# Hybrid decoder trunk on one core: the head norm moved ahead in VectorE's order, gate matmuls two steps later, output-projection pieces in steps 15 to 20

## The chip, the cores and the metric

One core of a Trainium2 chip runs the whole program. The metric is the device time of one execution in microseconds (us); lower is better. The kernel before was timed three times, and its median is 1612.19 us.

## The reference, cut to what matters

Two decoder layers over 272 tokens (16 learned ones and 256 of input) of width 1024, in float32. Each layer normalises its input, projects it once, and splits the result among three mixers that run side by side:

```python
z = rmsnorm(res) @ w_in[l]
u, dq, dk, dv, fq, fk, fv, fg = split(z)
ssm  = glu(gelu(state_space_scan(u)))          # 256 columns: a gate, x * sigmoid(g)
diff = rmsnorm(softmax_1 @ v - lam * softmax_2 @ v) * (1 - lam_init)   # 4 heads of 128
fox  = softmax(q k^T + forget bias) @ v        # 4 heads of 64
res  = res + concat(ssm, diff, fox) @ w_out[l]
res  = res + ffn(rmsnorm(res))                 # layer 0: dense SwiGLU; layer 1: top 2 of 8 experts
```

The change lies in the mixers of both layers. The rest is the same instructions in the same order.

## The kernel before, in words

**Stages.** Layer 0's projection and mixers (to 190 us of the trace), its output projection and dense feed-forward (to about 434 us), layer 1's projection and mixers (to 604 us), its output projection, routing, and from about 645 us a loop over eight expert jobs, which ends the program.

**Order of the work.** Each engine has its own hand-written program, and semaphores tie them together. In the mixers all of them walk through the same 23 steps (`STEPS`, L344; `attention` of each engine: TensorE L608, ScalarE L1321, VectorE L1719). The attention is cut into 18 units (L58): units 0 to 8 belong to the differential heads, units 9 to 17 to the forgetting heads. Unit 0 (and 9) holds the last 16 query rows of all four heads; then each head has one unit of 128 and one of 256 keys. `at(s)` (L355) gives the unit of a step: steps 0 to 8 take units 0 to 8, steps 9 to 11 none, steps 12 to 20 units 9 to 17. The differential head h is finished by its unit 2h+2, the forgetting heads by units 11, 13, 15 and 17.

**What a unit needs.** TensorE computes its scores three steps ahead (`scores`, L538), VectorE masks them and takes the maximum two steps ahead (`unit_scores`, L1680, lines L1687 and L1691), ScalarE takes exp (L1289), VectorE prepares the row scales (`unit_probs`, L1694). For the differential units GpSimd then multiplies the two maps and adds them (L1027 to L1029); for the forgetting units VectorE writes the product itself (L1708). TensorE transposes it (`turn_probs`, L561), ScalarE copies that out of the bank, and behind the last unit of a head TensorE multiplies by the values (`values`, L571).

**The head norm.** ScalarE copies a finished differential head out and squares it (`head_out`, L1308); TensorE averages the squares (`head_norm`, L591, group `hn`); ScalarE takes ln and exp (L1164, L1165) at step s for the head of step s-3; VectorE refines that with four instructions (L1508, L1509, L1511, L1512), of which the second releases the bank, and L1715 writes the head. VectorE's `head_norm` (L1711) runs in steps 5, 7, 9 and 11, as one of the last items of its step.

**State space.** In steps 0 to 7 TensorE sends one tile of inputs (`ssm_in`), VectorE does a scan of it (`ssm_scan`, L1606, from L1616 to L1626; in steps 2 and 5 it also turns the states, to L1637), else GpSimd turns them (`rotate`, L1039, L1046 to L1051); TensorE reads the states two steps later. GpSimd's order is fixed: product of unit 5, of unit 6, rotation 6, product of unit 7, rotation 7, product of unit 8. Step 10 holds the start of the GELU (`GELU_AT`), step 11 its end (`gelu_end`, L1665, with a reciprocal of 544 columns, L1669); the gate `glu` has 16 matmuls on TensorE (L598), four evacuations on ScalarE, all in step 12, and two halves on VectorE (L1672), in steps 13 and 14.

**Banks.** TensorE's results go to groups that take six banks in turn (`open_group`, L209): group n waits until group n-6 is released by the engine that reads it. Counted through the code, the second score group of unit 8 (step 5) takes the bank of the group `hn` of head 0, and the group of `fg0` (step 6, 16 matmuls with 4 output rows) takes that of the first score group of unit 8.

**Early pieces.** Banks 6 and 7 collect the output projection of two column blocks (`output_early`, L637). A piece is one matmul of 272 columns in layer 0 and of 512 in layer 1 (two instructions each). `mix_ready` (L627) makes pieces 2 to 5 wait for all four head norms and pieces 0 and 1 for both halves of the gate.

**TensorE's order in a step:** states, fillers (projection pieces with no unit of their own), scores, values, the norm's average, transposes, the gate, early pieces. Weights come over SyncE's queue; each load waits for the last group that used its slot.

Of the kernel before, what the change touches and what calls it, by code (L numbers as in the profile page):

```python
# [57 lines left out]
UNITS = [u for k in ("d", "f") for u in [(k, None, 2)] + [(k, h, t) for h in range(4) for t in range(2)]]  # L58
KIND_UNITS = len(UNITS) // 2

def heads_last(u):

    return UNITS[u][2] == 1
# [5 lines left out]
def build(nc, a, out):  # L69
    ctx = ExitStack()  # L70
    with ctx:
# [113 lines left out]
        def sm(i, n=8):  # L185
            return small[:, i:i + n]
# [42 lines left out]
        def release(ins, name):  # L229
            ins.then_inc(bank_free[groups[name][0]], 1)  # L230
# [97 lines left out]
        def last_chunk(fb, kind):  # L328
# [16 lines left out]
        FILLERS = {0: ("dv0",), 1: ("dv1",), 2: ("dv2",), 3: ("fv0",), 4: ("fv1",), 5: ("fv2",), 6: ("fg0",),  # L345
                   7: ("fqk0",), 8: ("fqk1",), 9: ("fqk2", "fqk3")}
        FORGET_AT = 7
        OUT_EARLY = [{13: ((0, 2), (0, 3)), 14: ((0, 4), (0, 5)), 15: ((1, 2), (1, 3)), 16: ((1, 4), (1, 5)),
# [3 lines left out]
        GELU_AT = (10, 10)  # L352
        POOL_PHASES = 6

        def at(s):  # L355

            if 0 <= s < KIND_UNITS:
                return s
            if KIND_UNITS + GAP <= s < len(UNITS) + GAP:
                return s - GAP  # L360
            return None

        def heads_last_at(s):
            return at(s) is not None and heads_last(at(s))
# [57 lines left out]
        def _(pe):  # L422
# [90 lines left out]
            def tile_of_states(l, i):  # L513
                if i < NST:
                    ssm_in(l, i)
                if i >= 2:
                    ssm_out(l, i - 2)
# [11 lines left out]
            def filler(l, n, key):  # L529
                i = int(key[-1])  # L530
                if key.startswith("dv"):
                    tokens(l, "dv", "dv", 512, i)
                elif key.startswith("fv"):
                    tokens(l, "fvg", "fv", 256, i)
                else:
                    features(l, n, "fvg" if key == "fg0" else "fqk", i)

            def scores(l, u):  # L538
                kind, h, t = UNITS[u]
                q0, kmax = P * t, sum(TT[t])  # L540
                if u == 0:
                    evacuated(pe, f"z{l}dk3")
                    evacuated(pe, f"z{l}dq3")
                if u == KIND_UNITS:
                    evacuated(pe, f"z{l}fqk3")
                    pe.wait_ge(ev("decay_rows"), before_layer(l, "decay_rows") + 2)
                for m in range(2 if kind == "d" else 1):
                    name = f"s{l}_{u}_{m}"
                    b = open_group(pe, name)
                    if kind == "d":  # L550
                        q, k = (x[64 * m:64 * m + 64, :, :] for x in (dqT, dkT))
                    else:
                        q, k = fqa[0:100, :, :], fka[0:100, :, :]
                    if h is None:
                        for hh in range(4):
                            ins = mm(b[TAIL * hh:TAIL * (hh + 1), 0:L], q[:, hh, L - TAIL:L], k[:, hh, :], True, True)
                    else:
                        ins = mm(b[:, 0:kmax], q[:, h, q0:q0 + P], k[:, h, 0:kmax], True, True)
                    close_group(ins, name)
# [48 lines left out]
            def attention(l, n):  # L608
                for s in range(STEPS):
                    if s < NST + 2:  # L610
                        tile_of_states(l, s)
                    for key in FILLERS.get(s, ()):
                        filler(l, n, key)
                    if s >= 0 and at(s + 3) is not None:
                        scores(l, at(s + 3))
                    if heads_last_at(s - 1):
                        values(l, at(s - 1))
                    if heads_last_at(s - 2) and UNITS[at(s - 2)][0] == "d":
                        head_norm(l, at(s - 2))
                    if at(s) is not None:  # L620
                        turn_probs(l, at(s))
                    if s == GELU_AT[l] + 2:
                        glu(l)
                    for i, k in OUT_EARLY[l].get(s, ()):
                        output_early(l, i, k)

            def mix_ready(l, k):  # L627
# [514 lines left out]
        def _(act):  # L1142
# [178 lines left out]
            def attention(l, filler_evac):  # L1321
                exps(l, 0)
                exps(l, 1)
                for s in range(STEPS):
                    if heads_last_at(s - 3) and UNITS[at(s - 3)][0] == "d":
                        head_rstd(l, at(s - 3))
                    if at(s + 2) is not None:
                        exps(l, at(s + 2))
                    for key in FILLERS.get(s, ()):
                        filler_evac(key)  # L1330
                    if s == GELU_AT[l]:
                        gelu(l)
                    if s == FORGET_AT:
                        log_sigmoid(l)
                    if heads_last_at(s - 1):
                        head_out(l, at(s - 1))
                    if at(s) is not None:
                        probs_evac(l, at(s))
                    if s == GELU_AT[l] + 2:
                        glu(l)  # L1340

            def dense_split_hi(c):
# [150 lines left out]
        def _(dve):  # L1493
# [32 lines left out]
            x, k, f, q, dt = (sm(120 + 8 * i) for i in range(5))  # L1526
# [145 lines left out]
            def glu(l, m):  # L1672

                evacuated(dve, f"glu{l}{2 + m}")
                step(v.tensor_scalar(glu_e[:, m, :], glu_e[:, m, :], 1.0, None, ALU.add))
                step(v.reciprocal(glu_e[:, m, :], glu_e[:, m, :]))  # L1676
                evacuated(dve, f"glu{l}{m}")
                v.tensor_tensor(mixedT[:, m, :], mixedT[:, m, :], glu_e[:, m, :], ALU.mult).then_inc(ev("ssm_out"), 1)

            def unit_scores(l, u):  # L1680
                kind, h, t = UNITS[u]
                kmax = sum(TT[t])
                maps = 2 if kind == "d" else 1
                for m in range(maps):
                    name = f"s{l}_{u}_{m}"
                    b = take(dve, name)
                    release(v.scalar_tensor_tensor(s_buf[u % 3][:, m, 0:kmax], b[:, 0:kmax], SCALE,  # L1687
                                                   mask[:, t, 0:kmax], ALU.mult, ALU.add), name)
                    evacuated(dve, name)
                at = 321 + 4 * (u % 3)  # L1690
                v.tensor_reduce(small[:, at:at + maps], s_buf[u % 3][:, 0:maps, 0:kmax], AX.X, ALU.max,  # L1691
                                negate=True).then_inc(ev("scores"), 1)
# [18 lines left out]
            def head_norm(l, h):  # L1711
                b = take(dve, f"hn{l}_{h}")
                dve.wait_ge(ev("head_rstd_first"), before_layer(l, "head_rstd_first") + h + 1)
                rsqrt(b[:, 0:L], f"hn{l}_{h}")
                v.scalar_tensor_tensor(mixedT[:, 2 + h, :], o_buf[:, h % 2, :], sm(46 + l, 1), rs_t[:, :],  # L1715
                                       ALU.mult, ALU.mult).then_inc(ev("diff_out"), 1)
                dve.wait_ge(ev("diff_out"), before_layer(l, "diff_out") + h + 1)

            def attention(l):  # L1719
                unit_scores(l, 0)  # L1720
                unit_scores(l, 1)
                unit_probs(l, 0)
                for s in range(STEPS):
                    if at(s + 2) is not None:
                        unit_scores(l, at(s + 2))
                    if at(s + 1) is not None:
                        unit_probs(l, at(s + 1))
                    if s < NST:
                        ssm_scan(l, s)
                    if s == GELU_AT[l]:  # L1730
                        gelu(l)
                    if s == GELU_AT[l] + 1:
                        gelu_end(l)
                    if s == FORGET_AT:
                        forget_gate(l)
                    if s == FORGET_AT + 1:
                        decay(l)
                    if heads_last_at(s - 3) and UNITS[at(s - 3)][0] == "d":
                        head_norm(l, UNITS[at(s - 3)][1])
                    if s - GELU_AT[l] in (3, 4):  # L1740
                        glu(l, s - GELU_AT[l] - 3)

            def add_residual(prefix, n, tiles=range(KD)):
                for k in tiles:
# [272 lines left out]
```

## Time and profile before

| | |
|---|---|
| Median of 3 runs (lowest to highest) | 1612.19 us (1609.27 to 1612.24) |
| The profiled execution | 1611.94 us |
| Its span, first to last instruction | 1610.4 us |
| TensorE matmul busy | 1543.0 us (96%) |
| VectorE busy | 1221.7 us (76%) |
| ScalarE busy | 972.9 us (60%) |
| GpSimd busy | 201.8 us (13%) |
| DMA | 442.61 MB, 275 GB/s on the mean |
| Chain of waits that ended last | TensorE 91%, VectorE 4%, DMA, GpSimd and issue 1% each |

The profiled execution took 1611.94 us, of which 1.5 us lie around its span. Times inside the trace count from the span's start. A busy time of TensorE is not a rate: at half clock the same matmuls are busy for longer. `PEclk` is the granted share of TensorE's clock: 1.00 is 2.4 GHz and 0.50 is 1.2 GHz.

### The profile page before, as it was taken

How to read it: one execution, taken by the hardware profiler on the slowest of the kernel's cores; microseconds unless marked ns; L12 is line 12 of the kernel's file. 1: busy time of each engine (PE TensorE's matmuls, PEld its weight loads, DVE VectorE, ACT ScalarE, POOL GpSimd, SP SyncE). 2: the span in 40 equal slices, each digit the busy share in tenths (PEclk: the TensorE clock that was granted, in tenths of full speed). 3: DMA queues.
4: the chain of work that ended last, by engine and by line, in shares of the span. 5: the costliest groups of instructions: out<-in, count | busy, mean ns of one | idle time of the engine just before them, and what ended most of it. 6: DMA issues, size and time to landing. Idle time of an engine off the chain costs nothing.

```text
span 1610.4 us, 21768 instructions
## 1 busy us (share of the span) xinstructions
PE 1543.0 (96%) x7530; PEld 1247.4 (77%) x7530; DVE 1221.7 (76%) x1297; ACT 972.9 (60%) x1228; POOL 201.8 (13%) x244
## 2 busy tenths in 40 slices
PE   7989889999999888999999999999999999999997
PEld 5646679999875555888888888888888888888785
DVE  5775648644517663888888988988888888888897
ACT  1322333333312233887888888888888888888785
POOL 4363000120007400600000000000000000001100
PEclk9998899999999899999999999999999999999999
DMA  8041149954504105999999999999999999999993
GB/s 265 1 157 53 22 145 256 314 178 139 183 27 157 53 1 209 340 395 386 388 390 368 384 390 365 385 388 362 389 392 357 392 391 357 394 387 360 350 393 129
DMA packets 210603, 442.61 MB, mean 275 GB/s; under 512 B 13603, under 2 KB 40809, under 8 KB 210553
## 3 DMA queue, kind: packets, MB, share of 16 engines
q1 hardware_dynamic: 203832, 427.45, 73.7%
q0 software_dynamic: 3200, 11.56, 2.1%
q10 hardware_dynamic: 3520, 2.95, 0.7%
q8 instruction: 30, 0.49, 0.1%
q14 instruction: 21, 0.16, 0.0%
HBM read 426.17 MB, written 15.76 MB: 274 GB/s over the span
## 4 chain that ended last, share of the span: by engine, by line
PE 91%; DVE 4%; DMA 1%; issue 1%; POOL 1%; ACT 1%; DVEq 0%; ACTq 0%; POOLq 0%
PE bank L424 88%; PE bank L835 1%; DMA weight_ring<-in_moe_w 1%; PE bank L568 1%; PE bank L799 0%; DVE weights_lo L1862 0%; DMA late_region<-in_x 0%; PE bank L764 0%; DVE hT L1521 0%; DVE sinT L1676 0%; POOL weight_ring L1027 0%; ACT weights_hi L1160 0%; DVE rstd L1508 0%; DVE late_region L1626 0%; DVE late_region L1625 0%
## 5 line engine op out<-in xcount | busy, mean ns | idle before, releaser
L1862 DVE TENSOR_TENSOR weights_lo<-weight_ring,weights_hi 128x2048 fp32r<-128x2048 f32 x338 | 772.4, 2290 | 122.3 <-ACT weights_hi L1160 122.2
L1160 ACT ACTIVATE weights_hi<-weight_ring 128x1024 fp32r<-128x1024 f32 x676 | 712.1, 1061 | 162.6 <-PE bank L424 150.9
L424 PE MATMUL bank<-weights_hi,expert_hT_hi 128*128 128x512 f32 x896 | 354.0, 395 | 2.4 <-DVE expert_hT_lo L1925 2.1
L424 PE MATMUL bank<-weights_hi,expert_hT_lo 128*128 128x512 f32 x896 | 349.9, 391 | 0.0
L424 PE MATMUL bank<-weights_lo,expert_hT_hi 128*128 128x512 f32 x896 | 349.2, 390 | 0.0
L424 PEld LDWEIGHTS bank<-weights_hi,expert_hT_hi 128*128 128x128 f32 x896 | 168.4, 188 | 36.7 <-issue 2.3
L424 PEld LDWEIGHTS bank<-weights_hi,expert_hT_lo 128*128 128x128 f32 x896 | 168.3, 188 | 35.8
L424 PEld LDWEIGHTS bank<-weights_lo,expert_hT_hi 128*128 128x128 f32 x896 | 168.5, 188 | 33.6
L424 PE MATMUL bank<-weights_hi,expert_gT_hi 128*128 128x512 f32 x448 | 175.3, 391 | 0.3 <-DVE weights_lo L1862 0.3
L424 PE MATMUL bank<-weights_hi,expert_gT_lo 128*128 128x512 f32 x448 | 174.6, 390 | 0.0
L424 PE MATMUL bank<-weights_lo,expert_gT_hi 128*128 128x512 f32 x448 | 174.5, 390 | 0.0
L424 PE MATMUL bank<-dense_hT_hi,dense_weights 128*128 128x272 f32 x704 | 135.7, 292 | 4.6 <-DVE dense_hT_lo L1761 4.4
L1755 DVE TENSOR_TENSOR dense_weights<-weight_ring,dense_weights 128x2048 fp32r<-128x2048 f32 (+1 forms) x34 | 75.7, 2229 | 71.0 <-ACT dense_weights L1160 70.3
L424 PE MATMUL bank<-hT,weight_ring 128*128 128x272 f32 (+1 forms) x480 | 120.3, 414 | 7.0 <-DVE hT L1521 7.0
L424 PEld LDWEIGHTS bank<-hT,weight_ring 128*128 128x128 f32 (+1 forms) x480 | 92.0, 193 | 35.4 <-issue 13.5
L424 PEld LDWEIGHTS bank<-dense_hT_hi,dense_weights 128*128 128x128 f32 x704 | 111.9, 190 | 5.8 <-issue 4.8
L1160 ACT ACTIVATE dense_weights<-weight_ring 128x2048 fp32r<-128x2048 f32 (+1 forms) x34 | 63.3, 1864 | 75.8 <-PE bank L424 72.0
L424 PE MATMUL bank<-dense_hT_lo,dense_weights 128*128 128x272 f32 x352 | 101.9, 290 | 0.0
L424 PEld LDWEIGHTS bank<-weights_hi,expert_gT_hi 128*128 128x128 f32 x448 | 84.2, 188 | 18.0 <-DVE weights_lo L1862 0.7
L424 PEld LDWEIGHTS bank<-weights_hi,expert_gT_lo 128*128 128x128 f32 x448 | 84.1, 188 | 17.5
L424 PEld LDWEIGHTS bank<-weights_lo,expert_gT_hi 128*128 128x128 f32 x448 | 84.2, 188 | 17.2
L1121 POOL DMA_DIRECT2D y_slots<-hT x7 | 3.8, 542 | 729.1 <-DVE hT L1968 729.1
(319 smaller groups left out, 1652.8 us busy)
## 6 DMA issues: line engine op xcount, KB each, us to landing
weight_ring<-in_moe_w SPq DMA_DIRECT2D x336, 1024.0 KB, 8.1
weight_ring<-in_dense_w SPq DMA_DIRECT2D x32, 1024.0 KB, 7.3
weight_ring<-in_w_in SPq DMA_DIRECT2D x8, 2048.0 KB, 10.3
weight_ring<-in_w_out SPq DMA_DIRECT2D x4, 2048.0 KB, 16.6
h_slots<-attn_temps SPq DMA_DIRECT2D x12, 514.0 KB, 10.8
attn_temps<-h_slots POOLq DMA_DIRECT2D x7, 514.0 KB, 7.3
y_slots<-hT POOLq DMA_DIRECT2D x7, 512.0 KB, 6.0
y_slots<-attn_temps SPq DMA_DIRECT2D x5, 512.0 KB, 10.8
```

Source lines behind the costliest of these rows:

```text
L424: return nc.tensor.matmul(o, lhsT, rhs, start=start, stop=stop)
L568: ins = nc.tensor.transpose(b[0:kn, P * kt:P * kt + P], a_buf[:, u % 2, k0:k0 + kn], ident)
L835: ins = nc.tensor.transpose(bank[4][:, P * i:P * i + P], g_e[:, fb % 2, P * i:P * i + P], ident)
L1121: g.dma_start(y_slots[j, :, :], ysb).then_inc(ev("y_stored"), 16)
L1160: return nc.scalar.activation(dst, src, ACT.Copy)
L1755: v.tensor_tensor(dw_lo[:, dsplit(c), 0:n], dslot(c), dw_hi[:, dsplit(c), 0:n].bitcast(F32), ALU.subtract).then_inc(ev("dense_split_lo"), 1)
L1862: v.tensor_tensor(w_lo[:, m % SPLITS, :], mslot(m), w_hi[:, m % SPLITS, :].bitcast(F32), ALU.subtract).then_inc(ev("split_lo"), 1)
```

## The change

Three things. In VectorE's step the head norm comes directly behind the unit's scores, ahead of the unit's row scales, the scan, the GELU parts and the forget gate; in step 11 it so comes ahead of `gelu_end`. The gate goes from step 12 to 14 on TensorE and ScalarE and from steps 13 and 14 to 15 and 16 on VectorE. The early pieces, in steps 13 to 20 before (two in each of 13 to 16, one in each of 17 to 20), now stand in steps 15 to 20, two in each. The GELU stays in steps 10 and 11. Both layers are alike. No instruction is added or taken away, and none of the moved ones is a DMA.

```diff
--- before.py
+++ after.py
@@ -345,11 +345,10 @@
         FILLERS = {0: ("dv0",), 1: ("dv1",), 2: ("dv2",), 3: ("fv0",), 4: ("fv1",), 5: ("fv2",), 6: ("fg0",),
                    7: ("fqk0",), 8: ("fqk1",), 9: ("fqk2", "fqk3")}
         FORGET_AT = 7
-        OUT_EARLY = [{13: ((0, 2), (0, 3)), 14: ((0, 4), (0, 5)), 15: ((1, 2), (1, 3)), 16: ((1, 4), (1, 5)),
-                      17: ((0, 0),), 18: ((0, 1),), 19: ((1, 0),), 20: ((1, 1),)},
-                     {13: ((0, 2), (0, 3)), 14: ((0, 4), (0, 5)), 15: ((1, 2), (1, 3)), 16: ((1, 4), (1, 5)),
-                      17: ((0, 0),), 18: ((0, 1),), 19: ((1, 0),), 20: ((1, 1),)}]
-        GELU_AT = (10, 10)
+        GLU_AT = 14
+        OUT_EARLY = {15: ((0, 2), (0, 3)), 16: ((0, 4), (0, 5)), 17: ((1, 2), (1, 3)), 18: ((1, 4), (0, 0)),
+                     19: ((1, 5), (0, 1)), 20: ((1, 0), (1, 1))}
+        GELU_AT = 10
         POOL_PHASES = 6
 
         def at(s):
@@ -619,9 +618,9 @@
                         head_norm(l, at(s - 2))
                     if at(s) is not None:
                         turn_probs(l, at(s))
-                    if s == GELU_AT[l] + 2:
+                    if s == GLU_AT:
                         glu(l)
-                    for i, k in OUT_EARLY[l].get(s, ()):
+                    for i, k in OUT_EARLY.get(s, ()):
                         output_early(l, i, k)
 
             def mix_ready(l, k):
@@ -1328,7 +1327,7 @@
                         exps(l, at(s + 2))
                     for key in FILLERS.get(s, ()):
                         filler_evac(key)
-                    if s == GELU_AT[l]:
+                    if s == GELU_AT:
                         gelu(l)
                     if s == FORGET_AT:
                         log_sigmoid(l)
@@ -1336,7 +1335,7 @@
                         head_out(l, at(s - 1))
                     if at(s) is not None:
                         probs_evac(l, at(s))
-                    if s == GELU_AT[l] + 2:
+                    if s == GLU_AT:
                         glu(l)
 
             def dense_split_hi(c):
@@ -1723,22 +1722,22 @@
                 for s in range(STEPS):
                     if at(s + 2) is not None:
                         unit_scores(l, at(s + 2))
+                    if heads_last_at(s - 3) and UNITS[at(s - 3)][0] == "d":
+                        head_norm(l, UNITS[at(s - 3)][1])
                     if at(s + 1) is not None:
                         unit_probs(l, at(s + 1))
                     if s < NST:
                         ssm_scan(l, s)
-                    if s == GELU_AT[l]:
+                    if s == GELU_AT:
                         gelu(l)
-                    if s == GELU_AT[l] + 1:
+                    if s == GELU_AT + 1:
                         gelu_end(l)
                     if s == FORGET_AT:
                         forget_gate(l)
                     if s == FORGET_AT + 1:
                         decay(l)
-                    if heads_last_at(s - 3) and UNITS[at(s - 3)][0] == "d":
-                        head_norm(l, UNITS[at(s - 3)][1])
-                    if s - GELU_AT[l] in (3, 4):
-                        glu(l, s - GELU_AT[l] - 3)
+                    if s - GLU_AT in (1, 2):
+                        glu(l, s - GLU_AT - 1)
 
             def add_residual(prefix, n, tiles=range(KD)):
                 for k in tiles:
```

## Rows read from the trace of the kernel before

**Rows 1.** Windows (us from start): engines' busy us (and instructions), PEclk, DMA share, GB/s
```profile
118.40:128.20 9.80, 9.80 (x25) 5.47 (x26) 6.07 (x16) 1.97 (x7) 0.00 (x0) 0.50 0.01 2
159.20:172.60 13.40, 9.33 (x23) 6.59 (x24) 11.97 (x24) 4.59 (x16) 0.00 (x0) 0.50 0.00 1
173.90:190.00 16.10, 14.30 (x88) 10.63 (x86) 10.37 (x27) 6.86 (x25) 0.00 (x0) 1.00 0.00 0
558.60:561.60 3.00, 3.00 (x7) 2.28 (x8) 2.13 (x5) 0.12 (x1) 0.00 (x0) 0.50 0.00 0
575.80:582.20 6.40, 3.12 (x7) 2.46 (x8) 6.12 (x11) 0.04 (x1) 0.00 (x0) 0.50 0.00 0
584.60:603.80 19.20, 18.63 (x87) 10.59 (x86) 10.65 (x28) 7.09 (x25) 0.00 (x0) 1.00 0.00 1
645.00:1592.00 947.00, 946.36 (x4310) 783.68 (x4309) 841.51 (x470) 766.41 (x807) 55.72 (x45) 1.00 1.01 374
```

**Rows 2.** Timeline of TensorE, layer 0: start, busy, instructions [idle before <- releaser]
```profile
113.56 0.70 PE L424 MATMUL bank<-late_region 64*128 64x256 f32 x2
...
118.31 1.22 PE L424 MATMUL bank<-late_region 64*128 64x256 f32 x2 [4.05 <-DVE rstd L1509]
...
126.56 4.72 PE L424 MATMUL bank<-hT,weight_ring 128*4 128x272 f32 x16
...
146.98 0.44 PE L568 MATMUL bank<-constants,weight_ring 128*128 128x128 f32 x2 [1.87 <-POOL weight_ring L1029]
...
167.37 6.55 PE L424 MATMUL bank<-cosT,w_glu 128*128 128x272 f32 x16 [3.84 <-issue]
...
190.00 24.07 PE L424 MATMUL bank<-mixedT,weight_ring 128*128 128x272 f32 x104 [0.57 <-ACT mixedT L1160]
```

**Rows 3.** Timeline of VectorE, layer 0, steps 5 to 7 (same columns)
```profile
109.36 0.21 DVE L1704 TENSOR_SCALAR small<-small 128x1 f32<-128x1 f32 x1
110.15 0.44 DVE L1616 TENSOR_TENSOR late_region<-bank,cosT 128x272 f32<-128x272 f32 x1 [0.58 <-PE bank L424]
...
119.64 0.88 DVE L1687 SCALAR_TENSOR_TENSOR weight_ring<-bank,causal_mask 128x256 f32<-128x256 f32 x2
...
124.91 0.44 DVE L1616 TENSOR_TENSOR late_region<-bank,cosT 128x272 f32<-128x272 f32 x1 [3.34 <-PE bank L424]
...
133.36 0.44 DVE L1616 TENSOR_TENSOR late_region<-bank,cosT 128x272 f32<-128x272 f32 x1 [4.10 <-PE bank L424]
```

**Rows 4.** Timeline of ScalarE, layer 0: the norm's first value for heads 0, 1, 3
```profile
109.78 0.43 ACT L1165 ACTIVATE rstd_first<-rstd_first 128x272 f32<-128x272 f32 x1
...
132.99 0.43 ACT L1165 ACTIVATE rstd_first<-rstd_first 128x272 f32<-128x272 f32 x1
...
162.67 0.43 ACT L1165 ACTIVATE rstd_first<-rstd_first 128x272 f32<-128x272 f32 x1
```

**Rows 5.** Timeline of GpSimd, layer 0: end of rotation 6, start of rotation 7
```profile
132.59 0.76 POOL L1051 TENSOR_TENSOR late_region<-late_region,attn_temps 128x272 f32<-128x272 f32 x1
...
137.41 1.37 POOL L1046 TENSOR_TENSOR late_region<-late_region,cosT 128x272 f32<-128x272 f32 x1 [2.25 <-DVE late_region L1626]
```

**Rows 6.** Timeline of VectorE, layer 0, steps 11 to 13
```profile
161.49 0.28 DVE L1687 SCALAR_TENSOR_TENSOR weight_ring<-bank,causal_mask 128x128 f32<-128x128 f32 x1
...
162.95 3.55 DVE L1669 RECIPROCAL cosT<-cosT 128x544 f32<-128x544 f32 x1
...
167.18 0.43 DVE L1508 TENSOR_TENSOR rstd<-rstd_first 128x272 f32<-128x272 f32 x1
...
169.47 0.42 DVE L1687 SCALAR_TENSOR_TENSOR weight_ring<-bank,causal_mask 128x256 f32<-128x256 f32 x1
...
171.37 0.35 DVE L1708 TENSOR_SCALAR weight_ring<-weight_ring,small 128x256 f32<-128x256 f32 x1
```

**Rows 7.** Timeline of TensorE, layer 1: the gate, and the end of the steps
```profile
579.08 5.51 PE L424 MATMUL bank<-cosT,w_glu 128*128 128x272 f32 x16 [4.20 <-issue]
...
603.78 1.95 PE L424 MATMUL bank<-weight_ring,mixedT 128*128 128x512 f32 x4 [0.57 <-ACT mixedT L1160]
```

## The prediction

> **What bounds the kernel now.** I read the windows first. From 645 to 1592 us TensorE is busy for 946.36 of 947.00 us at full clock [rows 1]: the expert loop takes what comes before it as it is, and a microsecond gained or lost in the mixers arrives at the end one to one. So only steps 5 to 21 of the two mixers count, and I went there with the timelines, asking at each idle time of TensorE who ended it.
>
> Layer 0 has four such places. At 118.31 a score matmul had waited 4.05 us for L1509, the norm's second instruction, because it takes the bank of head 0's average [rows 2]; behind it the clock is 0.50 for 9.80 us [rows 1]. At 146.98 the transposes of unit 8 had waited 1.87 us for GpSimd's product. At 167.37 the gate had waited 3.84 us [rows 2]; the profile says "issue", but VectorE's GELU end runs from the reciprocal at 162.95 to the norm at 167.18 [rows 6], and the gate needs it. The clock is at 0.50 from 159.20 to 172.60. At the end of the steps, from 173.90 to 190.00, TensorE is busy for 14.30 of 16.10 us. Layer 1 has the same stalls; behind its second one the clock is 0.50 for 3.00 us more (558.60), in its gate from 575.80 to 582.20, and its last stretch is nearly solid, 18.63 of 19.20 us [rows 1].
>
> **Part one, the norm ahead in steps 5 and 7.** Head 0's first value is there at 109.78 + 0.43 = 110.21 [rows 4], and the unit's scores end just before the row scales, whose last instruction stands at 109.36 [rows 3]. So the norm starts at 110.25 and its bank is free about 0.9 us later (two of its five instructions, which take 169.47 - 167.18 = 2.29 us together [rows 6]). TensorE comes for it at 113.56 + 0.70 = 114.26: the 4.05 us wait is gone.
>
> What is late next? Scan and norm together fill VectorE from 110.15 to 119.64 = 9.49 us in either order [rows 3]. The row scales (0.4 us, twice the 0.21 shown) now also come behind the norm, so unit 8's scores start at 110.25 + 9.49 + 0.4 = 120.1, not earlier than before. Their first bank is what `fg0` takes, at 120.6. TensorE has 126.56 - 118.31 = 8.25 us of work at half clock before `fg0`, 4.1 at full, and reaches it at 118.4: it waits 2.2 us. Then the chain before from `fg0` to head 1's first value, 126.56 to 133.42, is 6.86 us, 0.9 less at full clock [rows 2, 4]: ready at 126.6. VectorE has done scan 6 by then: 120.1, plus 1.93 (119.64 to 124.91, less the 3.34 idle), plus one scan, 133.36 to GpSimd's start at 137.41 = 4.0, gives 126.0 [rows 3, 5]. Norm 1 now comes ahead of the row scales and scan 7: 126.65 + 2.29 + 0.4 + 4.0 = 133.3, where scan 7 ended at 137.4. That is 4.0 us gained; rotation 7 and unit 8's product follow in 146.98 - 137.41 = 9.57 us [rows 2, 5]. The wait moved is on VectorE: behind the waiting norm 1 are queued scan 7 and unit 8's scales, and GpSimd and TensorE wait for these.
>
> Bounds: up to 5.6, if the rotation runs at 0.76 an instruction as rotation 6 did instead of the 1.37 with which rotation 7 begins [rows 5] (six instructions; forget gate and decay still run beside it, so the measured 9.57 is nearer). Down to about zero, if the new 2.2 us wait costs the clock, since `fg0` and the chain behind it would take some 4 us more. I take 3.0 in each layer.
>
> A rule bears on this. Rotation 7 ran beside norm 1 and its first instruction took 1.37, not 0.76 us [rows 5]. The Trainium skill (SBUF — State Buffer, on the shared port pair) says that a VectorE instruction with two SBUF inputs and a GpSimd one that reads SBUF exclude each other for its whole length. By it the norms would now hurt rotations 4 and 6, which have slack, and spare rotation 7; that is the 5.6 end.
>
> **The clock behind it.** TensorE's work up to unit 8's transposes starts 126.56 - 120.7 = 5.9 us earlier and loses 0.9 us of half clock, so instead of at 146.98 - 1.87 = 145.1 it arrives at 138.3, and waits to about 143: 4.7 us, longer than the 4.05 us wait behind which the clock was 0.50 for 9.80 us [rows 1, 2]. Some 10 us of projection matmuls follow. Full loss is half of 9.80 = 4.9 us, the least is nothing; I take 3.0. Layer 1 already paid 1.5 (half of 3.00 [rows 1]). Part one so brings 0 in layer 0 and -1.5 us in layer 1.
>
> **Part two, the norm ahead of the GELU's end.** From the scores at 161.49 VectorE is free at about 162.0, but head 3's first value comes at 162.67 + 0.43 = 163.10 [rows 4, 6]. It waits 1.1 us, then runs the norm, 2.29, and all else is later by 3.4 us: `gelu_end` finishes at 170.6. Before, the norm stood behind it, where nobody was waiting for VectorE but the next scores. The cover is gone.
>
> **Part three, the gate in step 14.** TensorE must now turn units 10 and 11 before the gate, and their products come from VectorE behind `gelu_end`: 169.47 to 171.37 + 0.35 is 2.25 us [rows 6], and 0.3 for the transposes. The gate starts 3.4 + 2.25 + 0.3 = 5.9 us later than its 167.37. The clock has no reason to be up: TensorE has only short pieces for 10 us, as in 159.20 to 172.60 and 575.80 to 582.20 [rows 1]. So the gate costs what it did, 6.55 and 5.51 us [rows 2, 7].
>
> Behind it there is less to do: two score groups and the transposes of units 10 and 11, seven instructions, 1.0 us (0.15 each at full clock, by 0.44 for two with their fill and drain [rows 2]; bound 1.5). All early pieces were and are behind the gate, so moving them saves nothing. In layer 0, 1.80 us of waits before 190.00 shrink to the last, 0.57 [rows 1, 2], since VectorE is ahead when TensorE comes. Layer 0: +5.9 - 1.0 - 1.2 = +3.7. Layer 1: +5.9 - 1.0 = +4.9.
>
> No queue of SyncE or GpSimd is passed by a moved step; weight loads follow TensorE's groups and have landed long before their use.
>
> **Sum.** 0 - 1.5 + 3.7 + 4.9 = +7.1 us on the execution's 1611.94: **1619.0 us**. The median is 0.25 above that execution, which I leave out.
>
> **Rivals.** The measurement can tell some 0.2%, 3.2 us, from no change.
>
> *B, faster: the clock never falls in steps 5 to 9 and is up for the gate.* It decides at two points: the 4.7 us wait before unit 8's transposes must be too short, and the gate must start warm. Part one then brings -4.0 and -5.5, the gate at full clock saves half of what is slow, 2.8 and 1.8: 8.6 - 9.5 - 4.6 = -5.5, so 1606.4. For it: the wait that preceded the long slow stretch is gone. Against: longer waits appear. The Trainium skill (TensorE: Matmul & The Clock Gate, on depth-cycling of PSUM queues) says that pauses between groups that cycle through banks make the clock swing; by it, removing a bank wait speaks for this rival, and the moved wait on `fg0` against it. 0.13.
>
> *C, no difference: the gain of part one arrives whole, only the gate is cold.* 8.6 - 9.5 = -0.9: 1611.0. For it: in layer 0 the clock fell only once in steps 5 to 9, behind the wait that goes. Against: the wait before unit 8 grows from 1.87 to 4.7 us. 0.20.
>
> *D, slower still: the 2.2 us wait at `fg0` costs the clock.* Then part one gains nothing and still pays 3.0 and 1.5: 8.6 + 4.5 = +13.1: 1625.0. 0.17.
>
> *A, the forecast,* 0.50, its own range 1613 to 1622.
>
> **How the numbers follow.** Slower by over 0.2% holds A and D, 0.67; C is same, 0.20; B is faster, 0.13. The range 1609.5 to 1625 takes in A, C and D and leaves B out.
>
> **What would show it.** In the changed profile the 4.05 us wait on L1509 is missing and one of about 2 us on L1687 stands before `fg0`; unit 8's transposes come about 3 us earlier, behind a wait of over 4 us; the clock falls behind that; the norm of head 3 waits 1.1 us for L1165; the gate starts about 12 us behind VectorE's scores of unit 10, where it was 5.9; the end of the steps is solid. The forecast is wrong if the clock stays up behind unit 8, or if the gate starts less than 4 us late.

## The result, and the profile after

The changed kernel took 1617.85 us, the median of 5 runs (1616.98 to 1619.20), beside 1610.38 us for the kernel before (1609.27 to 1612.24). The ratio is 1.0045, interval 1.003 to 1.0059: slower by some 7.5 us. The profiled execution took 1616.98 us with a span of 1615.4 us, 5.0 more than the span before. The forecast was 1619.0 us.

All lines of the changed kernel behind L351 have a number one lower than before: L423 is the matmul, L567 the transposes, L1507 and L1508 the first two instructions of the norm, L1686 the scores, L1668 the reciprocal, L1707 VectorE's product, L1028 the end of GpSimd's. TensorE in layer 0 of the changed kernel, from its timeline (start, busy, instructions, [idle before <- releaser]):

```profile
107.39 0.72 PE L423 MATMUL bank<-o_square,constants 128*128 128x272 f32 x2
...
112.94 0.70 PE L423 MATMUL bank<-late_region 64*128 64x256 f32 x4
...
120.17 5.52 PE L423 MATMUL bank<-hT,weight_ring 128*4 128x272 f32 x16 [2.60 <-DVE weight_ring L1686]
...
144.24 0.44 PE L567 MATMUL bank<-constants,weight_ring 128*128 128x128 f32 x2 [4.72 <-POOL weight_ring L1028]
...
164.98 0.90 PE L567 MATMUL bank<-constants,weight_ring 128*128 128x128 f32 x3 [3.50 <-DVE weight_ring L1707]
...
170.86 0.47 PE L567 MATMUL bank<-constants,weight_ring 128*128 128x128 f32 x1 [4.13 <-DVE weight_ring L1707]
...
172.32 5.30 PE L423 MATMUL bank<-cosT,w_glu 128*128 128x272 f32 x16
...
191.73 4.59 PE L423 MATMUL bank<-mixedT,weight_ring 128*128 128x272 f32 x19 [0.57 <-ACT mixedT L1159]
```

Read it against [rows 2]. All four score matmuls of unit 8 now go in one piece at 112.94: the 4.05 us wait is gone. In its place stand 2.60 us ahead of `fg0` and 4.72 us ahead of unit 8's transposes. The gate itself no longer waits; in front of it the transposes of units 9 and 10 (three blocks at 164.98, one at 170.86) wait 3.50 and 4.13 us for VectorE's products, and those of unit 11 follow at 171.84.

The windows of the same kernel, both layers (start:end, length, TensorE busy (instructions), granted clock, DMA share, GB/s):

```profile
120.70:124.10 3.40, 3.40 (x9) 0.50 0.02 5
...
144.40:147.80 3.40, 3.40 (x9) 0.52 0.00 0
...
158.30:175.30 17.00, 8.81 (x24) 0.50 0.01 1
175.30:191.73 16.43, 15.45 (x90) 1.00 0.00 0
...
533.20:537.00 3.80, 3.55 (x9) 0.56 0.00 0
...
557.20:561.00 3.80, 3.50 (x8) 0.55 0.00 0
...
571.40:588.20 16.80, 8.84 (x24) 0.50 0.00 0
588.20:608.97 20.77, 20.20 (x91) 1.00 0.00 1
650.00:1596.00 946.00, 945.42 (x4306) 1.00 1.01 375
```

The last row says again that TensorE is never idle in the expert loop. Against [rows 1]: the 9.80 us at half clock behind the bank wait became 3.40 inside `fg0`, and 3.40 us behind unit 8's wait are new in layer 0; in layer 1 there are 3.80 us there at 0.55, where there were 3.00 at 0.50. The cold stretch around the gate grew from 13.40 to 17.00 us, and in layer 1 from 6.40 to 16.80.

VectorE, layer 0, steps 7 and 11 of the changed kernel:

```profile
127.95 0.73 DVE L1507 TENSOR_TENSOR rstd<-rstd_first 128x272 f32<-128x272 f32 x1 [2.56 <-ACT rstd_first L1164]
...
129.53 0.88 DVE L1511 TENSOR_TENSOR rstd<-rstd,rstd_first 128x272 f32<-128x272 f32 x1
130.44 0.50 DVE L1714 SCALAR_TENSOR_TENSOR mixedT<-o_buf,small,rstd 128x272 f32<-128x272 f32 x1
...
160.35 0.28 DVE L1686 SCALAR_TENSOR_TENSOR weight_ring<-bank,causal_mask 128x128 f32<-128x128 f32 x1
...
162.06 0.44 DVE L1507 TENSOR_TENSOR rstd<-rstd_first 128x272 f32<-128x272 f32 x1 [1.11 <-ACT rstd_first L1164]
...
163.35 0.44 DVE L1511 TENSOR_TENSOR rstd<-rstd,rstd_first 128x272 f32<-128x272 f32 x1
...
165.31 3.55 DVE L1668 RECIPROCAL cosT<-cosT 128x544 f32<-128x544 f32 x1
...
169.54 0.42 DVE L1686 SCALAR_TENSOR_TENSOR weight_ring<-bank,causal_mask 128x256 f32<-128x256 f32 x1
...
171.43 0.35 DVE L1707 TENSOR_SCALAR weight_ring<-weight_ring,small 128x256 f32<-128x256 f32 x1
```

The norm waits 1.11 us for ScalarE, and the reciprocal starts 4.96 us behind the scores of unit 10 at 160.35 where it was 1.46 [rows 6], so 3.5 later. The gate's start at 172.32 is 11.97 us behind those scores. It was 167.37 - 161.49 = 5.88 us [rows 2, 6].

**Where the time went.** Each layer arrives at its own time, so I count from TensorE's average of head 0 (108.01 and 518.04 us before, 107.39 and 520.66 after), by the starts in TensorE's timelines:

| us behind head 0's average | layer 0 before | after | layer 1 before | after |
|---|---|---|---|---|
| unit 8's transposes | 38.97 | 36.85 | 38.98 | 36.84 |
| unit 9's scores | 48.91 | 48.40 | 50.60 | 48.38 |
| average of head 3 | 52.05 | 51.54 | 53.74 | 51.52 |
| gate | 59.36 | 64.93 | 61.04 | 64.92 |
| end of the steps | 81.99 | 84.34 | 85.74 | 88.31 |

The mixers lose 2.35 and 2.57 us, 4.9 of the 5.0 by which the spans differ.

How much a trace can tell here is limited, since there is one for each kernel, and the clock does not fall alike in all of them. `norm_11`, `gate_late` and `stall`, described below, have the instructions of the kernel before up to unit 9's scores. In all six of their layers it is 9.94 or 9.95 us from unit 8's transposes to unit 9's scores, while the kernel before has 9.94 in layer 0 and 11.62 in layer 1. The start of the expert loop varies too: behind the same last wait of 2.09 us, 7 of the 14 traces start it at full clock and 7 at half clock for some 3.4 us, and the loop then takes 965.3 to 966.3 us or 966.8 to 967.5. So a difference of one or two us between two traces is not yet an effect of an edit; the timed medians decide.

### The profile page after: what moved, and what is told of

It is laid out like the page before. It is cut to its first block, busy times and chain, and to the rows that moved or that the text cites. A ratio compares the mean times of both kernels' runs of the same rounds, so it can differ in the third digit from the quotient of the medians.

```text
span 1615.4 us, 21768 instructions
## 1 busy us (share of the span) xinstructions
PE 1540.3 (95%) x7530; PEld 1244.1 (77%) x7530; DVE 1221.3 (76%) x1297; ACT 974.0 (60%) x1228; POOL 199.4 (12%) x244
## 4 chain that ended last, share of the span: by engine, by line
PE 91%; DVE 5%; DMA 1%; ACT 1%; issue 1%; POOL 1%; DVEq 0%; ACTq 0%; POOLq 0%
PE bank L423 88%; PE bank L834 1%; DMA weight_ring<-in_moe_w 1%; PE bank L567 1%; DVE cosT L1668 0%; PE bank L798 0%; DVE weights_lo L1861 0%; DMA late_region<-in_x 0%; DVE weight_ring L1686 0%; PE bank L763 0%; DVE rstd L1511 0%; DVE sinT L1675 0%; ACT weights_hi L1159 0%; ACT rstd_first L1163 0%; DVE rstd L1507 0%
## 5 line engine op out<-in xcount | busy, mean ns | idle before, releaser
L423 PE MATMUL bank<-weights_hi,expert_hT_hi 128*128 128x512 f32 x896 | 353.7, 395 | 2.5 <-DVE expert_hT_lo L1924 2.1
L423 PE MATMUL bank<-weights_hi,expert_hT_lo 128*128 128x512 f32 x896 | 349.6, 390 | 0.0
L423 PE MATMUL bank<-weights_lo,expert_hT_hi 128*128 128x512 f32 x896 | 349.0, 389 | 0.0
L423 PEld LDWEIGHTS bank<-weights_hi,expert_hT_hi 128*128 128x128 f32 x896 | 168.2, 188 | 36.9 <-issue 2.3
L423 PEld LDWEIGHTS bank<-weights_hi,expert_hT_lo 128*128 128x128 f32 x896 | 168.2, 188 | 35.9
L423 PEld LDWEIGHTS bank<-weights_lo,expert_hT_hi 128*128 128x128 f32 x896 | 168.4, 188 | 33.8
L423 PE MATMUL bank<-weights_hi,expert_gT_hi 128*128 128x512 f32 x448 | 175.0, 391 | 0.0
L423 PE MATMUL bank<-weights_hi,expert_gT_lo 128*128 128x512 f32 x448 | 174.4, 389 | 0.0
L423 PE MATMUL bank<-weights_lo,expert_gT_hi 128*128 128x512 f32 x448 | 174.4, 389 | 0.0
L423 PE MATMUL bank<-dense_hT_hi,dense_weights 128*128 128x272 f32 x704 | 135.8, 292 | 4.5 <-DVE dense_hT_lo L1760 4.4
L423 PE MATMUL bank<-hT,weight_ring 128*128 128x272 f32 (+1 forms) x480 | 122.2, 418 | 12.2 <-DVE hT L1520 7.0
L423 PEld LDWEIGHTS bank<-hT,weight_ring 128*128 128x128 f32 (+1 forms) x480 | 92.1, 194 | 42.8 <-issue 22.1
L423 PEld LDWEIGHTS bank<-dense_hT_hi,dense_weights 128*128 128x128 f32 x704 | 111.9, 190 | 5.7 <-issue 4.8
L423 PE MATMUL bank<-dense_hT_lo,dense_weights 128*128 128x272 f32 x352 | 101.9, 290 | 0.0
L423 PEld LDWEIGHTS bank<-weights_hi,expert_gT_lo 128*128 128x128 f32 x448 | 84.1, 188 | 17.6
L423 PEld LDWEIGHTS bank<-weights_hi,expert_gT_hi 128*128 128x128 f32 x448 | 84.1, 188 | 17.3
L423 PEld LDWEIGHTS bank<-weights_lo,expert_gT_hi 128*128 128x128 f32 x448 | 84.1, 188 | 17.2
```

The source lines that it names most:

```text
L423: return nc.tensor.matmul(o, lhsT, rhs, start=start, stop=stop)
```

## The experiments

All kernels were timed beside the kernel before, in the same job, and the differences are from those medians. The lines quoted here have the numbers of the kernel before; in `stall` the matmul is L422 and ScalarE's copy L1161.

**One part of the order at a time.** `norm_57` is the kernel before with the head norm ahead in steps 5 and 7 alone; `norm_11` has it ahead in step 11 alone, `norm_all` in all four steps. The gate and the pieces stay.

```diff
+                    if s in (5, 7) and heads_last_at(s - 3) and UNITS[at(s - 3)][0] == "d":
+                        head_norm(l, UNITS[at(s - 3)][1])
                     if at(s + 1) is not None:
                         unit_probs(l, at(s + 1))
...
-                    if heads_last_at(s - 3) and UNITS[at(s - 3)][0] == "d":
+                    if s not in (5, 7) and heads_last_at(s - 3) and UNITS[at(s - 3)][0] == "d":
```

(With `(11,)` and `(5, 7, 9, 11)` in the two others. `...` marks lines left out, here and below.)

> The kernel before, with the head norm ahead of row scales and scan in steps 5 and 7 only (part one alone). My theory: unit 8's transposes 2 to 3 us earlier in each layer, behind a wait of about 4.7 us, the clock falls behind that, and about half is given back: -2.7 us over both layers (-0.17%). Rival 1, the clock eats it all: 0 us. Rival 2, the norm in these steps is itself what made the changed kernel slower: +3 us or more.

Measured: 1611.91 us, ratio 1.0008 (0.9999 to 1.0017), 0.9 us slower. I had expected 2.7 us of gain; part one alone is worth nothing.

> The kernel before, with the head norm ahead of the GELU's end in step 11 only (part two alone). My theory: the gate starts 3.4 us later in each layer (1.1 us wait for ScalarE plus 2.3 us norm), of which layer 1 pays all and layer 0 nearly all: +6 us (+0.37%). Rival, the norm is hidden because it has to run before the next scores in any case: 0 to +2 us.

Measured: 1617.17 us, ratio 1.0043 (1.0029 to 1.0057), 6.1 us slower, near two layers of the 1.1 + 2.3 us of part two (6.8). Its gate starts 10.80 us behind head 3's average in both layers, 3.49 later than the 7.31 before.

> The kernel before, with the head norm ahead in steps 5, 7, 9 and 11 and the gate where it was (parts one and two). My theory: -2.7 + 6 = +3.3 us. Rival, the slowdown is all in the late gate: -2.7 us.

Measured: 1617.67 us, ratio 1.0045 (1.0032 to 1.0059), 6.6 us slower: near the sum of the two above, 7.0, and not the +3.3 that I expected with a gain in part one. In its trace unit 9's scores do come 1.4 us earlier than in `norm_11`, in both layers, but at the end of the steps only 0.3 and 0.15 us of that are left; its gate again starts 10.80 us behind head 3's average.

**The gate and the early pieces, without the norm.** `gate_late` is the changed kernel with the norm back in its old place. The gate and the pieces stay moved together, so no run has the pieces' share by itself.

```diff
-                    if heads_last_at(s - 3) and UNITS[at(s - 3)][0] == "d":
-                        head_norm(l, UNITS[at(s - 3)][1])
                     if at(s + 1) is not None:
                         unit_probs(l, at(s + 1))
...
+                    if heads_last_at(s - 3) and UNITS[at(s - 3)][0] == "d":
+                        head_norm(l, UNITS[at(s - 3)][1])
                     if s - GLU_AT in (1, 2):
```

> The changed kernel with the head norm back in its old place (part three alone). The gate then waits for the GELU's end, the norm of head 3 behind it (2.3 us), scores and products of units 10 and 11 (2.25 us) and two transposes (0.3 us): it starts 4.8 us later than before in each layer. Behind it TensorE has 1.0 us less to do, in layer 0 another 1.2 us less to wait: +3.8 and +2.6 us, +6.4 us in all (+0.4%). If so, parts two and three do not add up, since the norm of head 3 is ahead of units 10 and 11 in either order. Rival, they add up: then part three alone is 5 to 7.5 us less parts one and two, about +3 us.

Measured: 1620.53 us, ratio 1.006 (1.0046 to 1.0073), 9.5 us slower. The gate starts 12.20 us behind head 3's average in both layers, 4.9 later than before (7.31). Behind VectorE's `gelu_end` now stand the norm, 2.3 us, and then units 10 and 11, 2.25 us, and TensorE has to turn these first. So the costs don't add up: 0.9 + 6.1 + 9.5 is 16.5, and the change costs 7.5. Once the gate comes behind units 10 and 11, the norm of head 3 is ahead of it in either order, and moving it costs only its 1.1 us wait (13.40 us in the changed kernel against 12.20). Seen from the other side, `norm_all` already has the gate 3.5 us late, its new place adds 2.6, and the timed cost goes from +6.6 to +7.5, which the intervals don't separate. So there is no share of the 6.1 us that belongs to the gate's new place by itself: the norm's 2.3 us are paid by whichever of the two moves comes first.

I had expected +6.4 us for `gate_late`. The gate is as late as said (4.9 for 4.8), and in the traces the steps end 3.8 and 3.7 us later, for 3.8 and 2.6. Another 2.3 us lie behind layer 1's mixers, of which the expert loop, which starts at half clock in this trace, has 1.4. The rest is open.

**Does the clock take part one's gain?** The trace of `norm_57` suggested it: unit 8's transposes wait 4.86 us, 4.78 in layer 1, and TensorE runs at half clock behind that, for 6.20 and 4.50 us.

```profile
143.74 0.69 PE L568 MATMUL bank<-constants,weight_ring 128*128 128x128 f32 x2 [4.86 <-POOL weight_ring L1029]
```

```profile
143.70:149.90 6.20, 6.16 (x14) 0.50 0.00 0
555.00:559.50 4.50, 4.50 (x10) 0.50 0.00 0
```

`fill8` and `fill8_norm57` put one of step 9's two projection groups into that wait, without and with the norm ahead in steps 5 and 7.

```diff
-                   7: ("fqk0",), 8: ("fqk1",), 9: ("fqk2", "fqk3")}
+                   7: ("fqk0",), 8: ("fqk1", "fqk2"), 9: ("fqk3",)}
```

> The kernel before, with the projection group fqk2 moved from step 9 to step 8, ahead of unit 8's transposes. TensorE waits 1.9 us there (2.1 in layer 1), and the group has 3.8 us of work. It can fill no more than the wait: -1.9 us a layer, and in layer 1 the clock that fell behind the wait stays up (-1.5 us): -5 us in all. The bank wait of step 5 stays.

> The same group moved, with the norm ahead in steps 5 and 7. If the gain of part one is eaten by the clock that falls behind the 4.7 us wait (my theory now), then 3.8 us of work in this wait leaves about 1 us of it, the clock stays up, and both gains arrive: scores of unit 9 some 5 us earlier in each layer than with the norm alone, about -10 us in all. If the norm in steps 5 and 7 has another cost (rival), this kernel is no faster than the one with the moved group alone, -5 us.

Measured: `fill8` 1608.21 us, ratio 0.9985 (0.9976 to 0.9994), 2.2 us faster; `fill8_norm57` 1599.03 us, ratio 0.9931 (0.9917 to 0.9945), 11.4 us faster. The second came as expected (-10), the first brought less than half of the 5 us expected: unit 9's scores come 1.1 and 2.7 us earlier than before, and at the end of the steps 1.3 and 1.8 are left. The norm ahead costs 0.9 us without the moved group and brings 9.2 us with it. In `fill8_norm57` the wait before unit 8 is down to 1.40 and 1.17 us, and unit 9's scores come 5.8 and 6.1 us earlier than before. From unit 8's transposes to unit 9's scores of layer 0 it is 12.88 us in `norm_57` and 6.29 in `fill8_norm57`. Of the 6.59 less, 3.9 are the 16 matmuls that now run in the wait, at full clock, and 2.7 are the clock, near half of the slow stretch of 6.20. So the clock takes back what part one gained in `norm_57` (2.4 us at unit 8's transposes in layer 0), and the gain comes out where work fills the wait.

`after_fill8` makes the same move in the changed kernel.

> The changed kernel with one projection group moved from step 9 to step 8 (fqk1 and fqk2 in step 8, fqk3 in step 9). Theory (the clock took part one's gain, and the two later parts cost what they cost whatever happens in steps 5 to 9): the same move was worth 12.3 us beside the norm ahead in steps 5 and 7 (from +0.9 to -11.4 us), so here 7.5 - 12.3 = -4.8 us against the kernel before, about 1605.6. Rival (the move is worth only what it gave alone, 2.2 us): +5.3 us, about 1615.7.

Measured: 1609.74 us, ratio 0.9998 (0.9989 to 1.0007). The move brings 7.7 us, between my two values (12.3 and 2.2). In the traces it brings 9.3 us in the mixers here, 12.8 from `norm_57` to `fill8_norm57`. Of the 3.5 us between them, 1.4 lie ahead of unit 9's scores: behind almost the same wait (4.72 us) the slow stretch of the changed kernel's trace had been only 3.40 us, though both kernels have the same instructions there. The other 2.1 lie behind unit 9's scores, where this kernel gives 1.4 us back and `fill8_norm57` gains 0.7; why is open. So part one with the wait filled pays for parts two and three, and no more.

**Which of the two norms.** `norm_5` and `fill8_norm5` leave the norm of head 1 behind scan 7 and move only that of step 5 (the edit of `norm_57` with `(5,)`).

> The move of fqk2 to step 8, with the norm ahead in step 5 only; the norm of head 1 stays behind scan 7. Theory (what matters is the bank wait of step 5, whose norm is the 4.05 us wait; in step 7 the two orders pay alike, since the norm behind scan 7 runs beside GpSimd's rotation 7 and slows it by 2.7 us, and the norm ahead of it delays scan 7 by its 2.3 us): between -9.5 and -12 us against the kernel before, as with both norms ahead. Rival (the norm out of rotation 7's way in step 7 carries much of the gain): -6 us or less.

> The kernel before with the norm ahead in step 5 only; no projection group is moved. In the last kernel of this kind (fill8_norm5) GpSimd's product of unit 8 was done 34.4 us behind head 0's average, 2.5 us earlier than where the norm of head 1 stood ahead of scan 7. TensorE arrives at unit 8's transposes some 31.8 us behind the average, so it waits about 2.7 us instead of 4.8. Theory (the norm ahead in step 7 was itself a cost of 2.3 us a layer, since it stands ahead of scan 7, on which the transposes hang): 2.3 us less a layer than with both norms ahead, +0.9 - 4.6 = about -3.7 us against the kernel before. Rival (whatever the length of the wait, the slow clock behind it takes the gain): between -1 and +1 us.

Measured: `fill8_norm5` 1596.68 us, ratio 0.992 (0.9906 to 0.9933), 13.2 us faster, the lowest median of all; `norm_5` 1604.27 us, ratio 0.9961 (0.9949 to 0.9972), 6.6 us faster. The first expectation missed a little on the good side. The second (-3.7) was exceeded, and it shows that a reason I gave for the first was wrong: the two orders in step 7 do not pay alike, since `norm_5` and `norm_57`, whose intervals lie apart, differ by 7.5 us. With the group moved it is 13.2 against 11.4, which the intervals don't separate. VectorE and GpSimd in `norm_5` (head 0's average is at 107.31):

```profile
131.31 0.72 DVE L1626 TENSOR_TENSOR_SCAN late_region<-small,late_region 128x272 f32<-128x272 f32 x1
...
132.50 0.42 DVE L1508 TENSOR_TENSOR rstd<-rstd_first 128x272 f32<-128x272 f32 x1
```

```profile
132.24 1.31 POOL L1046 TENSOR_TENSOR late_region<-late_region,cosT 128x272 f32<-128x272 f32 x1
...
140.98 0.72 POOL L1029 TENSOR_TENSOR weight_ring<-weight_ring 128x256 f32<-128x256 f32 x1
```

GpSimd in the changed kernel:

```profile
135.28 1.01 POOL L1045 TENSOR_TENSOR late_region<-late_region,cosT 128x272 f32<-128x272 f32 x1 [3.28 <-DVE late_region L1625]
...
143.46 0.72 POOL L1028 TENSOR_TENSOR weight_ring<-weight_ring 128x256 f32<-128x256 f32 x1
```

Rotation 7 starts 24.93 us behind the average in `norm_5`, 27.89 in the changed kernel: 2.96 us, which is the norm's own 2.99 (127.95 to 130.94). From there to the end of unit 8's product it takes 9.46 us with the norm beside it and 8.90 without. So the norm beside the rotation slows GpSimd by 0.56 us, and ahead of scan 7 it delays it by 3.0. And with a shorter wait before unit 8, 2.32 us, TensorE stays at full clock in layer 0 (in layer 1, behind 1.87 us, it doesn't: unit 9's scores come 11.59 us behind unit 8's transposes there, 9.95 in layer 0):

```profile
120.80:124.00 3.20, 3.20 (x8) 0.50 0.00 0
124.00:154.60 30.60, 27.05 (x126) 1.00 0.23 69
154.60:164.90 10.30, 6.21 (x15) 0.51 0.01 2
```

**Work into the gate's wait.** `stall` is the kernel before with the six early pieces of heads 0 to 2 in step 12, ahead of the gate, where TensorE waits 3.84 us for the GELU; `both` adds that to `fill8_norm57`, and `fill8_norm57_p3` adds three of the six.

```diff
                     if s == GELU_AT[l] + 2:
+                        pe.wait_ge(ev("gelu_arg"), before_layer(l, "gelu_arg") + 1)
+                        for i, k in OUT_STALL:
+                            output_early(l, i, k)
                         glu(l)
...
-                    pe.wait_ge(ev("diff_out"), before_layer(l, "diff_out") + DH)
+                    pe.wait_ge(ev("diff_out"), before_layer(l, "diff_out") + k - 1)
```

(`OUT_STALL` is `((0, 2), (1, 2), (0, 3), (1, 3), (0, 4), (1, 4))`; the last changed line lets a piece wait for the norm of its own head alone. The pieces of head 3 stand in step 13. In `fill8_norm57_p3` the three are (0, 2), (0, 3) and (0, 4); (0, 5) is in step 13, column block 1 stays in 14 and 15.)

> The kernel before, with six early pieces (heads 0 to 2, both column blocks, each waiting for its own head norm only and for the GELU's argument, behind which the banks are read) in step 12 ahead of the gate, where TensorE waits 3.8 to 4.2 us for the GELU's end; the pieces of head 3 behind the gate. They are 2.8 us of work in layer 0 and 5.2 in layer 1. Theory: work put ahead of the gate's wait is free, and it keeps the clock from falling or brings it up earlier: -3 us in layer 0, -4.5 in layer 1, -7 us in all. Rival: layer 0 is bound by VectorE behind the gate, so only layer 1 gains: -4 us.

> Norm ahead in steps 5 and 7, the group in step 8 and the six pieces ahead of the gate. The two lie in different steps, so they add: about -16 us.

> The best kernel so far (-11.4 us) with three of the six early pieces of heads 0 to 2 ahead of the gate, where TensorE waits for the GELU's end, and three left behind it. Theory (pieces ahead of the gate cost only where they strip TensorE of the work that covers VectorE's gate halves, and three are left as cover): the idle 3.8 us hold three pieces at half clock, about 1 us each, so up to -3 more in each layer less what the cover loses: -13 to -16 us. Rival (any piece ahead is lost again behind the gate): -8 to -11 us.

Measured: `stall` 1615.96 us, ratio 1.0042 (1.0028 to 1.0056), 5.6 us slower; `both` 1602.85 us, ratio 0.9959 (0.9946 to 0.9973), 7.5 us faster, so 3.9 worse than without the pieces; `fill8_norm57_p3` 1597.30 us, ratio 0.9919 (0.9905 to 0.9932), 12.6 us faster, 1.2 better than without, which the two intervals don't separate. Of the first I expected a gain of 7 us and it is a loss; in the second the pieces were to add 6 us of gain (16 for 10) and took 3.9 away; the third falls short of the 13 to 16 expected. TensorE in `stall`, layer 0:

```profile
167.12 3.90 PE L422 MATMUL bank<-cosT,w_glu 128*128 128x272 f32 x16
...
176.46 2.21 PE L422 MATMUL bank<-attn_temps,late_region 128*64 128x256 f32 x10 [3.04 <-ACT attn_temps L1161]
```

Windows of `stall` (behind that wait, and the start of the expert loop), then the start of the loop in the kernel before:

```profile
176.46:186.00 9.54, 9.33 (x35) 0.50 0.00 0
646.44:649.90 3.46, 3.46 (x9) 0.56 0.52 210
```

```profile
644.58:648.00 3.42, 3.42 (x15) 1.00 0.24 96
```

The pieces do fill the wait, and the gate then runs at full clock, 3.90 in place of 6.55 us. But TensorE then comes to the values of unit 11 3.04 us too soon for the chain through VectorE and ScalarE, and the work behind that wait runs at half clock for 9.54 us. Those pieces had been the work behind the gate. Layer 0 so ends 0.8 us later than before. That accounts for a part of the loss only: the profiled span is 3.5 us longer, and the timed difference is 5.6. Another 1.6 us lie in the expert loop of that execution (967.46 us from its first matmul at 646.44 to the end, 965.82 from 644.58 before): it starts at half clock, and before it started at full clock. Whether that comes from the edit, one trace of each can't say. Where the rest lies is open.

## Why the prediction was right, and where it was not

The direction, the mechanism that decides it (the gate some 6 us late) and the range hold: the forecast A, 1619.0 against 1617.85 us. Step by step:

- **Bank wait.** Gone, as said, with a wait of 2.60 us ahead of `fg0` in its place (forecast 2.2).
- **Part one, 3.0 us earlier at unit 8.** Mis-sized: 2.1 in both layers. `fg0` was taken at full clock, but runs at half for 3.40 us and takes 5.52, so the norm of head 1 began 20.56 us behind the average, not 18.64. That is rival D's mechanism at a lower price. The norm beside rotation 6 then took 2.99, not 2.29 us, and rotation and product 8.96 in place of 9.57.
- **The clock behind it, 3.0 and 1.5 us.** Too dear. From unit 8's transposes to unit 9's scores it is 9.94 us before and 11.55 after in layer 0, 1.6 lost; in layer 1, 11.62 and 11.54, nothing more lost. So part one comes to -0.5 and -2.2 us in this trace, not 0 and -1.5. The 1.5 us that layer 1 was said to have paid already are that one trace's (11.62, where six layers with the same instructions have 9.94 or 9.95). Timed, part one is +0.9 by itself and +0.5 behind part two (`norm_all` less `norm_11`), so the -2.7 us of the trace are not what it brings.
- **What I didn't see in part one.** I named scan 7 as queued behind the waiting norm 1 and still counted the step as one gain. It is two parts of opposite sign: `norm_5` is at -6.6 us, `norm_57` at +0.9, so the norm of step 7 costs 7.5. In these two traces unit 8's transposes come 2.2 and 2.9 us later with it, and from there to unit 9's scores it takes 2.9 and 0.5 us more. The norm of step 5 frees a bank that TensorE waits for. The norm of step 7 frees none that anyone waits for and stands ahead of what the transposes hang on.
- **Parts two and three, gate 5.9 us later.** 6.1 from head 3's average, by the same terms: 1.11 us of wait, 2.3 for the norm, then 169.54 to 171.78 for units 10 and 11. `norm_11` confirms the first two by themselves (+6.1 timed, 6.8 by its terms); `gate_late` shows that the terms don't stand for themselves, since the norm is part of the gate's delay in either order: against `norm_all` the gate's new place adds 2.6 us to its start, against the kernel before 4.9.
- **Behind the gate.** Forecast -2.2 in layer 0 and -1.0 in layer 1. Measured 22.63 to 19.41 and 24.70 to 23.39, so -3.2 and -1.3. In layer 0 1.25 of it is the gate itself, 5.30 for 6.55, which I had left as it was.
- **Sum.** +7.1 forecast, +4.9 in the trace by these steps, +7.5 timed. The changed kernel's profiled execution was the fastest of its five and that of before lay 1.6 above its median, which covers the gap between trace and timing. So the forecast was 2.2 too high by the steps, from the clock's terms and the gate's own length, and that the timed median comes so near it is partly luck. The timed runs say the same: part one costs 0.9 us where -1.5 was forecast, which leaves 6.6 for parts two and three where 8.6 was, so two misses of some 2 us cancel.

Rival B failed in the gate, which stayed cold for 17.00 us, and in steps 5 to 9, where the clock fell twice. But its ground was in part sound. Of pauses between groups that cycle through banks, the Trainium skill (TensorE: Matmul & The Clock Gate, on depth-cycling of PSUM queues) says that they make the clock swing; the trace agrees in part: behind the 2.60 us bank wait ahead of `fg0` the clock fell for 3.40 us, and with the 4.05 us one removed and the wait before unit 8 filled, `fill8_norm5` keeps full clock from the end of `fg0` to unit 9's scores in layer 0 and is 13.2 us faster. On the shared port pair, the Trainium skill (SBUF — State Buffer, Who interferes with whom) says that a two-SBUF-input VectorE instruction and a GpSimd one that reads SBUF block each other. The trace agrees for single instructions: L1511 takes 0.88 us beside rotation 6 and 0.44 alone. Rotation 7 did not come down to 0.76 us an instruction with the norm gone: its six took 0.75 to 1.23 us in the changed kernel, with the forget gate's VectorE work beside most of them.

## What to carry to other kernels

When one wait of the bottleneck engine is taken away, ask where that engine arrives early next, and move work into that place with the same edit: what the two norms brought went from a loss of 0.9 to a gain of 9.2 us with one projection group moved. Cut an order change into its single instances before costing it: the same move frees a bank in one step and blocks a scan in the next. A delay that several edits share is paid once, so parts measured alone don't sum, and which part gets the blame depends on the order in which they are added. And work that looks idle behind a late stage may be what covers the stage after it.

## What the runs showed of the hardware

- A wait does not fix what the clock costs behind it, and the same instructions don't either. Behind 4.72 us the changed kernel was at half clock for 3.40 us, behind 4.86 and 4.78 us `norm_57`, with the same instructions there, for 6.20 and 4.50, and behind 4.05 us the kernel before for 9.80. After 2.32 us in layer 0 of `norm_5` it stayed at full clock. Behind the same 2.09 us wait ahead of the expert loop it was at half clock for some 3.4 us in 7 traces and at full clock in 7. The 2.60 us ahead of `fg0` were followed by 3.2 to 3.8 us at half clock or close to it in the windows shown.
- VectorE's five norm instructions take 2.29 us alone and 2.99 beside GpSimd's rotation, while the same five beside rotation 7 make the nine GpSimd instructions of rotation 7 and product 8 longer by only 0.56 us (9.46 for 8.90).
